# The last output products of a hybrid encoder layer: another order around them, and other addresses for half-tile weights

## The diff under test

Two things are changed, and nothing of what is computed.

First, the order around the last output products. VectorE makes updates 0 and 1 before the low half of U_OUT+6, updates 2 and 3 right after it, then `ulo` 0 to 3 in a row, and so on; ScalarE's high halves of U_OUT+7 and U_OUT+8 move behind the squares of tiles 3 and 5. Updates 2 and 3 wait on a semaphore of their own, `four_done`, which TensorE raises at block (7, 3), the second of unit U_OUT+5. Second, the last two units of each down are split into `whi_n` and `wlo_n`, views of `hi4` and `lo4`, 64 and 192 bytes behind `whi` and `wlo`.

```diff
+NARROW = tuple(u + KF - i for u in DOWN_AT for i in (2, 1))
...
+        whi_n, wlo_n = hi4w[0][:, :, 0:UNIT], lo4w[0][:, :, 0:UNIT]
...
+        def split_of(j, slot):
+            narrow = isinstance(j, int) and 2 * j + slot in NARROW
+            return ((whi_n, wlo_n) if narrow else (whi, wlo))
...
-                nc.scalar.activation(whi[:, slot, :], raw[:, slot, :], ACT.Copy).then_inc(hi_done, 1)
+                nc.scalar.activation(split_of(j, slot)[0][:, slot, :], raw[:, slot, :], ACT.Copy).then_inc(hi_done, 1)
...
-                if d in (0, 2, 4):
-                    hi_u(U_OUT + 6 + d // 2)
+                if d in (0, 4, 6):
+                    hi_u(U_OUT + (6 if d == 0 else 5 + d // 2))
                 u_upper(d)
                 square(2, d)
...
-                if n == 1:
-                    dve.wait_ge(unit_used, U_OUT + max(OUT_BLOCKS.index((KD - 1, d)) // 8 + 1, 5 + (d > 1)))
+                if n == 1 and 2 <= d < 4:
+                    dve.wait_ge(four_done, 1)
+                elif n == 1:
+                    dve.wait_ge(unit_used, U_OUT + OUT_BLOCKS.index((KD - 1, d)) // 8 + 1)
...
-            for d in range(KD):
-                if d in (0, 4, 7):
-                    lo_u(U_OUT + (6 if d == 0 else 7 if d == 4 else 8))
-                if d == KD - 1:
-                    u_lower(d - 1)
-                update(1, d, bank[d])
-                if 0 < d < KD - 1:
-                    u_lower(d - 1)
-            u_lower(KD - 1)
+            for d in (0, 1):
+                update(1, d, bank[d])
+            lo_u(U_OUT + 6)
+            for d in (2, 3):
+                update(1, d, bank[d])
+            for d in range(4):
+                u_lower(d)
+            for d in (4, 5):
+                update(1, d, bank[d])
+            lo_u(U_OUT + 7)
+            for d in (4, 5):
+                u_lower(d)
+            update(1, 6, bank[6])
+            lo_u(U_OUT + 8)
+            u_lower(6)
+            update(1, 7, bank[7])
+            u_lower(7)
             lo_u(U_OUT + 9)
...
-                        ins = three(half_out(norm, d, hf), v % 2, k * P, rhi, rlo, k == 0, k == 7)
+                        ins = three(half_out(norm, d, hf), v % 2, k * P, rhi, rlo, k == 0, k == 7, whi_n, wlo_n)
...
                     if n % 8 == 7:
                         ins.then_inc(unit_used, 1)
+                    if n == OUT_BLOCKS.index((KD - 1, 3)):
+                        ins.then_inc(four_done, 1)
```

More of the change, by code:

```diff
@@ L335, in build @@
         sh_copied, sh_added, first_scaled = sem("sh_copied"), sem("sh_added"), sem("first_scaled")
-        rb_copied = sem("rb_copied")
+        rb_copied, four_done = sem("rb_copied"), sem("four_done")
         xsw_loaded = [sem(f"xsw_loaded{i}") for i in range(2)]
@@ L1181, in lo @@
                 dve.wait_ge(hi_done, 2 * j + (slot + 1))
-                nc.vector.tensor_tensor(wlo[:, slot, :], raw[:, slot, :], whi[:, slot, :],
+                up, low = split_of(j, slot)
+                nc.vector.tensor_tensor(low[:, slot, :], raw[:, slot, :], up[:, slot, :],
                                         ALU.subtract).then_inc(lo_done, 1)
```

## What the kernel has to compute

```python
h = modulate(rms_norm(x, ffn1_norm), sh1, sc1)
x = x + 0.5 * g1 * swiglu(h, ffn1_w1, ffn1_w3, ffn1_w2)          # D_FF = 2816
h = modulate(rms_norm(x, mix_norm), sh2, sc2)
z = h @ w_in                                                      # 28 column blocks of 128
y = concat(hgrn2_mixer(z...), rglru_mixer(z...)) @ w_out          # 1024 x 1024
x = x + g2 * y
h = modulate(rms_norm(x, ffn2_norm), sh3, sc3)
x = x + 0.5 * g3 * swiglu(h, ffn2_w1, ffn2_w3, ffn2_w2)
return rms_norm(x, final_norm)
```

## Baseline

| | us |
|---|---|
| median of three runs | 1010.76 |
| range of the three | 1009.74 to 1012.5 |
| the profiled execution | 1010.33 |
| its span, first to last instruction | 1008.7 |
| TensorE busy in it | 978.2 |

### Its profile

How to read it: one execution, slowest core, us unless ns; L and a number is a source line. 1 busy time by engine, 2 the same in 40 slices (tenths; PEclk the granted TensorE clock), 3 DMA queues, 4 the chain that set the end, 5 groups by cost and what they waited for, 6 DMA issues and landing times.

```text
span 1008.7 us, 18624 instructions
## 1 busy us (share of the span) xinstructions
PE 978.2 (97%) x6956; PEld 852.0 (84%) x6956; DVE 764.0 (76%) x1052; ACT 505.9 (50%) x700; POOL 232.3 (23%) x193
## 2 busy tenths in 40 slices
PE   7999899999999999999999989999999999999997
PEld 5779899999888888686677767788999999988887
DVE  6777688887787868879899995877788877883334
ACT  6545345445432224588977973565444444533311
POOL 0023355453121401100100000402545445200100
PEclk9999999999999999999999999999999999999999
DMA  9556667765788836722221202235666767652322
GB/s 349 220 169 159 184 174 209 191 181 174 272 285 295 302 115 222 219 95 81 67 85 43 80 27 70 78 119 134 197 180 188 215 155 209 203 191 86 105 84 84
DMA packets 64470, 163.79 MB, mean 162 GB/s; under 512 B 5696, under 2 KB 8016, under 8 KB 64416
## 3 DMA queue, kind: packets, MB, share of 16 engines
q1 hardware_dynamic: 44720, 110.79, 30.6%
q0 software_dynamic: 18416, 50.16, 20.4%
q10 hardware_dynamic: 1280, 2.10, 0.8%
HBM read 158.83 MB, written 2.10 MB: 160 GB/s over the span
## 4 chain that ended last, share of the span: by engine, by line
PE 76%; DVE 7%; DMA 6%; ACT 5%; issue 4%; POOL 1%; SPq 1%; DVEq 0%; POOLq 0%; ACTq 0%
PE psum L2003 15%; PE psum L2004 14%; PE psum L2005 14%; PE psum L2092 8%; PE psum L2093 8%; PE psum L2094 8%; DMA sraw_a<-ws 2%; DMA raw<-ws 2%; DMA early<-wada 2%; PE psum L2400 1%; PE psum L2394 1%; DVE lo L1465 1%; DVE wlo L1182 1%; PE psum L2324 1%; PE psum L2325 1%
## 5 line engine op out<-in xcount | busy, mean ns | idle before, releaser
L1182 DVE TENSOR_TENSOR wlo<-raw,whi 128x1024 fp32r<-128x1024 f32 x94 | 119.3, 1270 | 108.6 <-ACT whi L617 108.3
L617 ACT ACTIVATE whi<-raw 128x1024 fp32r<-128x1024 f32 x92 | 97.3, 1058 | 200.2 <-PE psum L2005 189.7
L2003 PE MATMUL psum<-ghi,whi 128*128 128x512 f32 (+2 forms) x384 | 143.4, 373 | 0.0
L2004 PE MATMUL psum<-glo,whi 128*128 128x512 f32 (+2 forms) x384 | 142.6, 371 | 0.0
L2005 PE MATMUL psum<-ghi,wlo 128*128 128x512 f32 (+2 forms) x384 | 142.6, 371 | 0.0
L2003 PE MATMUL psum<-hhi,whi 128*128 128x512 f32 x304 | 122.5, 403 | 1.9 <-DVE wlo L1182 1.9
L2092 PE MATMUL psum<-forms,hi 128*128 128x256 f32 x432 | 119.7, 277 | 0.0
L2093 PE MATMUL psum<-forms,hi 128*128 128x256 f32 x432 | 119.5, 277 | 0.0
L2094 PE MATMUL psum<-forms,lo 128*128 128x256 f32 x432 | 119.5, 277 | 0.0
L2005 PE MATMUL psum<-hhi,wlo 128*128 128x512 f32 x304 | 118.7, 390 | 0.0
L2004 PE MATMUL psum<-hlo,whi 128*128 128x512 f32 x304 | 118.6, 390 | 0.0
(11 more groups left out here) (297 smaller groups left out, 2376.7 us busy)
## 6 DMA issues: line engine op xcount, KB each, us to landing
raw<-wu SPq DMA_DIRECT2D x96, 512.0 KB, 3.4
ada<-wada POOLq DMA_DIRECT2D x56, 512.0 KB, 5.2
sraw_a<-ws SPq DMA_DIRECT2D x36, 512.0 KB, 6.1
raw<-ws SPq DMA_DIRECT2D x36, 512.0 KB, 6.3
sraw_b<-ws SPq DMA_DIRECT2D x36, 256.0 KB, 4.3
sraw_a<-ws POOLq DMA_DIRECT2D x18, 512.0 KB, 6.0
raw<-ws POOLq DMA_DIRECT2D x18, 512.0 KB, 5.9
early<-wada SPq DMA_DIRECT2D x16, 512.0 KB, 15.2
```

Of the source, the lines that this page charges most:

```text
L617: nc.scalar.activation(whi[:, slot, :], raw[:, slot, :], ACT.Copy).then_inc(hi_done, 1)
L1182: nc.vector.tensor_tensor(wlo[:, slot, :], raw[:, slot, :], whi[:, slot, :], ALU.subtract).then_inc(lo_done, 1)
L2003: nc.tensor.matmul(dst, a, rhi, start=start, stop=False)
L2004: nc.tensor.matmul(dst, a, rlo, start=False, stop=False)
```

## Expected

TensorE, busy for 97% of the span, was taken as the bound, so only its waits, low clock or shorter instructions could earn time. 4.07 + 1.0 = 5.1 us off 1010.33 gave 1005.3 us, range 1003.9 to 1008.4.

## Measured

New time over old: 0.995, so faster.

The changed kernel took 1004.5 us (median of 12 runs, 999.56 to 1010.47) against 1010.25 us (12 runs, 1004.84 to 1014.54) of the kernel before on the same chip. The ratio is 0.995, 95% interval 0.9927 to 0.9973. The forecast was 1005.3. The medians differ by 5.75 and 4.2 us, and the two intervals together reach from 1.3 to 7.4 us: the kernel is faster, but single runs of either kernel scatter by more than the gain, and its size can't be read from them to a microsecond.

What follows compares the result with a forecast made beforehand.

Steps and rivals of the forecast that it cites:

- Part 1: Around the last output products: the new order removes a 2.33 us TensorE wait and 1.74 us of slow clock, together 4.07.
- the sums had cover: Third norm's sums on TensorE at 652.4: POOL's last addition was to end at 651.3, leaving 1.1 us of cover.
- the order of POOL and `ulo` 3: Both were to start near 637.3; VectorE's `ulo` 3 was taken first, POOL working until about 640.7, TensorE losing nothing.
- Rival (a): POOL's first addition goes before `ulo` 3; TensorE waits 0.75 us ahead of U_OUT+7, clock stays up: 1006.1 us; chance 0.25.
- Part 2: Half tiles of both downs: shifted weights save 0.0065 us a matmul, 78 matmuls or 0.51 us per down, together 1.0 us.
- Rival (b): Half tiles of the downs: the weights' address isn't what makes 0.1133 of 0.1198 us, worth 0: 1006.3 us; chance 0.10.
- (c): Around the last output products: clock falls though the wait is short or gone, 1.7 us back: 1007.0 to 1007.8; chance 0.10.
- (d): Half tiles of the downs: shifted weights collide with the moving tile, 20.5 us more at full-width cost: 1026.8 us; chance 0.03.
- (e): Behind U_OUT+8's low half: `ulo` 6, 7 or last sums late, or later weight loads absorb gain: up to 1007.3; chance 0.10.

Runs made afterwards that it cites:

- the filled wait: Kernel before, with eight filling matmuls of 128 columns ahead of TensorE's wait for the low half of U_OUT+8; stretch from U_OUT+5 to the sums 23.70 us against 25.15.
- semaphore without order: Kernel before, with updates 2 and 3 waiting on `four_done` and the old order kept; stretch from U_OUT+5 to the sums 22.48 us against 25.15.
- fourth-ulo-late kernel: Changed kernel, with `ulo` 3 moved behind updates 4 and 5 and the low half of U_OUT+7; stretch from U_OUT+5 to the sums 21.31 us against 21.76.

## Review

### Why the prediction was right, and where it wasn't

**Part 1, the wait and the clock: right in mechanism, 0.7 us too much.** 4.07 us were forecast and 3.39 came. Updates 2 and 3 ran where the sum had them (2.7 us after the start of U_OUT+5), the low half of U_OUT+8 was early, the sums had cover, the clock stayed up. The split of the loss in 2.33 us of waiting and 1.74 of clock is borne out by the filled wait: the clock cost 1.63, the first matmul behind the wait the other 0.11. The reading that the half level came 1.1 us after work had resumed is off: the trace has it 0.9 us after, at 650.89. And VectorE had seven updates and six `ulo` in front of the late low half, not six of each. Neither changes anything in the sum.

**The step that failed is the order of POOL and `ulo` 3.** The forecast let VectorE come first; POOL did, in all five profiles with this order of VectorE and the semaphore (it began 0.07 us ahead of the `ulo` in each, and the four `ulo` took 4.88 us). Rival (a) put `ulo` 3's end 9.15 us after the start of U_OUT+5 (640.5 - 631.35); it came 8.93 us after it, because POOL's addition took 2.41 us and not the 2.66 of the earlier trace rows. The 0.56 us by which `ulo` ended behind that addition stayed as it was. Rival (a) had TensorE lose 0.75 us there; it lost 0.55 in waiting and 0.13 in the first matmuls behind the wait, which together are the 0.68 us missing from the forecast. Moving `ulo` 3 away brought back 0.45 of them.

The argument for VectorE first was that POOL's last addition was not held up by 0.19 us beside a `ulo`. That `ulo` had begun first and was at its end, so the row said nothing about who wins when both are about to begin. Nor is POOL free of VectorE: its first addition shared 0.40 us with the end of a low half in the kernel before and took 2.66 us, 0.19 us in semaphore without order and took 2.45, 0.16 in the changed kernel (with the third `ulo`) and took 2.41. The Trainium skill ("SBUF — State Buffer", section "Who interferes with whom") says of a VectorE instruction with two inputs in SBUF and a GpSimd one reading SBUF that the first to start wins; the traces agree: POOL, 0.07 us ahead, held the `ulo`, and the low half in the fourth-ulo-late kernel, while updates, with one input in PSUM, are not held.

**Part 2: right in kind, its size 0.8 us and not 1.0.** 48 half tiles got 0.29 us shorter (0.31 forecast), in both downs. The stages show 0.4 us each instead of 0.51: the 78 matmuls gave 0.47 by the measured step, and behind the first down the wait for `hlo` took back 0.09, where the forecast let it stay as it was. Rival (b) fell: the address of the weights changed the interval by 0.006 us. That is against what the prediction drew from the Trainium skill ("TensorE: Matmul & The Clock Gate", section "Step-by-step: what each phase is for"), that with a read port of their own for the weights their address would be of no influence. Whether the moving operand lost bandwidth, which is what the Trainium skill denies there, or the loading of weights by itself sets the interval at 256 columns, no run separates. But the reason given, that the new weights sit at the addresses of the fast rows, would have misled for full tiles, where those addresses cost 0.0052 us.

**The semaphore** was costed as a step that moves two updates; that it carries 2.67 of the 3.39 us by itself, and that the order without it would lose 2.3, was not seen.

**The sum.** 3.39 + 0.8 = 4.2 us, and 1010.33 - 4.2 = 1006.1, the number of rival (a). The forecast's 1005.3 lies nearer to the measured medians, 1004.5 and 1004.73, but that is luck and no merit of its step: the medians carry an uncertainty of 2 to 3 us. The other rivals: (c) no fall in that stretch; (d) no collision at 256 columns; (e) the sums kept 1.1 us of cover, and the wait behind them is 0.97 us before and after; the waits of TensorE for low halves in the second up projection are 1.29 us before, 0.79 and 1.61 in the two profiles of the changed kernel, so that part of (e) is within the scatter.

### What to carry to other kernels

A semaphore raised in the middle of a unit can be worth more than the new order of the work behind it (here 2.67 of 3.39 us); try it first and by itself. Where two engines exclude each other, don't forecast which one comes first if their starts coincide in the sum (0.07 us decided it here), but place between them work that doesn't meet the other (here updates that read PSUM). When single runs scatter by more than the change, cut the trace at events of the engine that bounds it and compare stages: they repeated to some hundredths of a microsecond.

### What the runs showed that was not expected

**The weights' address acts both ways**: 0.1138 against 0.1198 us at 256 columns, 0.2319 against 0.2267 at 512, with moving tiles at the same 128 past a multiple of 256. What it depends on is open; the address of the moving tiles was never varied.

**The clock can fall while the trace shows no idle time of TensorE**, during matmuls of two columns or just behind them, for some 3 us and at a cost of 1.6 us at that place, 0.5 to 1.1 us by the up projection, in 5 of 12 profiles.

**Most of the scatter of the runs lies ahead of the change**, in the first up projection. The changed kernel's two profiles differ by 8.2 us there, and by 1.1 us, the other way, in all that follows (the spans differ by 7.1). Waits of TensorE in the first 360 us, of the slower and then of the faster of the two:

```profile
PE psum L2110 <- DVE lo L1475: 6.0, 2, 3.1
```

```profile
PE psum L2110 <- DVE lo L1475: 0.2, 1, 0.2
```

That is 5.8 us of the 8.2. The slower one also has the clock at its half level twice in this stage, once at such a wait (window of TensorE: length, busy, granted clock, DMA share, GB/s), where the faster one has 1.00:

```profile
139.10:142.50 3.40, 3.12 (x14) 0.50 0.03 4
```

The chain of the slower one has, ahead of these low halves, this transfer of weights (start us, us):

```profile
105.60 8.99 DMA sraw_a<-ws
```

Between 100 and 140 us its DMA moved 172 GB/s, against 185 in the faster one. That can be a consequence of the waiting as well as its cause. Why the same transfers come late in one run and not in another was not tried, nor was an earlier load there. These waits are 6.0 and 0.2 us in the two profiles, so in the slower one they are more than this whole change brought.
